# Expert-retrieval stage of a hybrid trunk layer: routing spread over pairs of rows, gate exponentials one turn ahead, chunk sums finished inside the next chunk's first turn

**Profile.** How to read it: one execution, slowest core, us unless ns; L and a number is a source line. 1 busy time by engine, 2 the same in 40 slices (tenths; PEclk the granted TensorE clock), 3 DMA queues, 4 the chain that set the end, 5 groups by cost and what they waited for, 6 DMA issues and landing times.

```text
span 3324.9 us, 44012 instructions
## 1 busy us (share of the span) xinstructions
PE 2788.3 (84%) x15826; PEld 1586.0 (48%) x15826; DVE 1886.5 (57%) x4200; ACT 790.3 (24%) x1700; POOL 855.0 (26%) x812
## 2 busy tenths in 40 slices
PE   6989989898999999888898967777777777877776
PEld 4756665676666666665343423333333333323322
DVE  1018977544333333235777578786776577665554
ACT  2113333014222222132123122222212221222122
POOL 0000000000000000001333444445444544455552
PEclk8999997999999999799999988889898999899999
DMA  5202230211111111066898999999999999999997
GB/s 200 63 36 86 99 107 15 95 51 48 33 33 33 33 33 36 12 229 247 341 358 344 360 378 387 403 380 416 379 413 408 421 387 411 409 421 413 420 420 288
DMA packets 139461, 801.73 MB, mean 241 GB/s; under 512 B 15543, under 2 KB 26551, under 8 KB 53912
## 3 DMA queue, kind: packets, MB, share of 16 engines
q0 software_dynamic: 92160, 671.13, 49.6%
q1 hardware_dynamic: 47128, 128.24, 11.3%
HBM read 785.42 MB, written 13.89 MB: 240 GB/s over the span
## 4 chain that ended last, share of the span: by engine, by line
DMA 20%; PE 13%; DVE 10%; issue 6%; POOL 3%; ACT 2%; POOLq 0%; DVEq 0%; ACTq 0%; SPq 0%; PEldq 0%
DMA pr_rows<-in_p_uv,pr_now 18%; PE pr_psy L2576 9%; DVE pr_rows L2851 4%; POOL pr_rows L2471 3%; PE pr_pss L2544 2%; DMA pr_mg<-gate_scratch 1%; PE pr_pss L2522 1%; PE pr_pss L2530 1%; DVE pr_top_i L2770 1%; DMA pr_w<-in_w_branch 1%; ACT pr_diag L2656 1%; DVE pr_top L2767 1%; ACT pr_act L2651 1%; DVE pr_weight L2861 0%; DVE pr_best_i L2770 0%
## 5 line engine op out<-in xcount | busy, mean ns | idle before, releaser
L2576 PE MATMUL pr_psy<-pr_rows,pr_diag 128*128 128x512 f32 x2432 | 1174.5, 637 | 348.6 <-ACT pr_diag L2656 343.9
L2471 POOL DMA_INDIRECT pr_rows<-in_p_uv,pr_now x640 | 761.0, 1189 | 938.1 <-PE pr_psy L2576 824.8
L2576 PEld LDWEIGHTS pr_psy<-pr_rows,pr_diag 128*128 128x128 f32 x2432 | 479.3, 203 | 1034.3 <-issue 656.7
L2851 DVE CUSTOM_DVE_ANT_0 pr_rows<-pr_rows,h_tok 128x1024 f32<-128x1024 f32 x384 | 465.5, 1225 | 257.3 <-DMA pr_rows<-in_p_uv,pr_now 255.3
L2851 DVE CUSTOM_DVE_ANT_0 pr_rows<-pr_rows,pr_part 128x1024 f32<-128x1024 f32 x256 | 308.7, 1224 | 124.4 <-DMA pr_rows<-in_p_uv,pr_now 121.7
L1858 POOL TENSOR_TENSOR yT<-rw_sys,rw_bmask 128x128 f32<-128x128 f32 x40 | 18.1, 453 | 1311.5 <-DVE rw_sys L1957 1311.5
L2651 ACT ACTIVATE pr_act<-pr_dot 128x2 f32<-128x2 f32 x320 | 65.0, 203 | 1110.3 <-DVEq L2855 1110.2
L1363 PE MATMUL rw_gate_ps<-hT,rw_gate_w 128*128 128x320 f32 x768 | 268.7, 472 | 2.8 <-ACT rw_gate L1352 2.8
L2656 ACT ACTIVATE pr_diag<-con,pr_weight 128x128 f32<-128x128 f32 x640 | 222.1, 394 | 107.5 <-DVE pr_weight L2861 104.8
L1363 PEld LDWEIGHTS rw_gate_ps<-hT,rw_gate_w 128*128 128x128 f32 x768 | 133.3, 194 | 58.4 <-issue 16.8
L423 PE MATMUL hg_ps<-hT,hg_w 128*128 128x320 f32 x512 | 140.5, 438 | 13.7 <-DMA hg_w<-in_w_in 13.7
(11 more groups left out here) (432 smaller groups left out, 3311.4 us busy)
## 6 DMA issues: line engine op xcount, KB each, us to landing
hg_ada_w<-in_w_ada SPq DMA_DIRECT2D x16, 1024.0 KB, 5.1
rw_gate_w<-in_w_in SPq DMA_DIRECT2D x24, 512.0 KB, 4.2
pr_rows<-in_p_uv,pr_now POOLq DMA_INDIRECT x640, 11.9
st_ada_w<-in_w_ada SPq DMA_DIRECT2D x4, 2048.0 KB, 17.6
hg_w<-in_w_in SPq DMA_DIRECT2D x16, 512.0 KB, 3.6
rw_w<-in_w_in SPq DMA_DIRECT2D x15, 512.0 KB, 3.7
gate_scratch<-rw_gate SPq DMA_DIRECT2D x24, 320.0 KB, 4.2
mg_w<-in_w_branch SPq DMA_DIRECT2D x12, 512.0 KB, 8.7
```

Of the source, the lines that this page charges most:

```text
L2471: nc.gpsimd.indirect_dma_start(out=rows[:, r].rearrange("p u d -> p (u d)"), out_offset=None, in_=A["p_uv"], in_offset=bass.IndirectOffset ...
L2576: last = nc.tensor.matmul(ps_y[:, c % 2, a], diag[:, r], rows[:, r, 1, a * 512:(a + 1) * 512], start=(first and r == 0), stop=False, skip_ ...
L2851: nc.vector.tensor_tensor_reduce(out=rows[:, r, 0], in0=rows[:, r, 0], in1=h_tok[c % 2], scale=1.0, scalar=0.0, op0=ALU.mult, op1=ALU.add, ...
```

**Starting point.**

- time, median of 3 runs: 3322.05 us (3319.78 to 3334.97)
- profiled execution: 3326.72 us, span 3324.9 us
- busy in the span: PE 84%, VectorE 57%, ScalarE 24%, POOL 26%
- gathers (pool queue): 640, 671.13 MB, 49.6% of the DMA engines' span
- the stage with the gathers: first issued at 1542.9 us, last at 3288.2 us

**Computes.**

```python
def block(hb):                                     # 128 tokens
    q = (hb @ lp['p_wq']).reshape(P_BLOCK, P_HEADS, 2, P_KEY_DIM // 2)
    s1 = jnp.einsum('thd,nd->thn', q[:, :, 0], lp['p_key1'])
    s2 = jnp.einsum('thd,nd->thn', q[:, :, 1], lp['p_key2'])
    v1, i1 = lax.top_k(s1, P_TOPK)
    v2, i2 = lax.top_k(s2, P_TOPK)
    cand = (v1[..., :, None] + v2[..., None, :]).reshape(P_BLOCK, P_HEADS, P_TOPK * P_TOPK)
    sc, ci = lax.top_k(cand, P_TOPK)
    expert = (jnp.take_along_axis(i1, ci // P_TOPK, axis=-1) * P_NKEYS
              + jnp.take_along_axis(i2, ci % P_TOPK, axis=-1))
    gate = jax.nn.softmax(sc.astype(jnp.float32), axis=-1)
    act = jax.nn.gelu(jnp.einsum('td,thkd->thk', hb, u_tab[expert]))
    return jnp.einsum('thk,thkd->td', gate * act, v_tab[expert])
# x = x + g2 * block(h) for each block; then rms_norm(x) * final gain
```

**Change tried.** The routing's steps, which stood in lumps behind whole turns, are cut finer (two lists in a step instead of four, four heads instead of all) and dealt out behind every batch of two rows. The exponentials and the normalising of the next part's gates move into the turn before the one that uses them. The copy of the old chunk's sums, its transposes, and the next chunk's scores with their copy move from between two chunks into the new chunk's first turns; the exponential, copies and transposes stand in the middle of a turn, after its second batch. In the last turn of all, the last two rows are batches of their own, and the copy, transposes, residual, squares and output of the last chunk go by halves. Batches had two rows before too.

```diff
...
+        def next_part(c, i):
+
+            return PART_AT.get((c, i + 1) if i + 1 < TURNS else (c + 1, 0))
+
+        LAST = [slice(0, 2), slice(2, 4), slice(4, 6), slice(6, 7), slice(7, 8)]
         EARLY = 12
...
-                def turn(c, i, first):
+                def turn(c, i, first, y_of=None):
                     g = i + c * TURNS
                     for r in range(RING):
+                        if r == RING // 2 and y_of is not None:
+                            pe.wait_ge(y_taken, y_of + 1)
+                            transposes(y_of, lambda k: y_tok[:, k * P:(k + 1) * P], t_done)
...
-                    turn(c, 0, True)
+                    turn(c, 0, True, c - 1 if c else None)
+                    if 1 <= c < NCH - 1:
+                        scores(c + 1)
...
-                    pe.wait_ge(y_taken, c + 1)
-                    transposes(c, lambda k: y_tok[:, k * P:(k + 1) * P], t_done)
+                def last_sums(c):
+
+                    for a in range(2):
+                        pe.wait_ge(half_taken, a + 1)
+                        for k in range(4):
+                            o = slice((4 * a + k) * P, (4 * a + k + 1) * P)
+                            last = nc.tensor.transpose(ps_y[:, c % 2, a, k * P:(k + 1) * P], y_tok[:, o], K.ident)
+                        last.then_inc(half_t, 1)
+                    for a in range(2):
+                        pe.wait_ge(half_sq, a + 1)
+                        for k in range(4 * a, 4 * a + 4):
+                            last = nc.tensor.matmul(ps_y[:, c % 2, 0, 0:P], K.ones, sq_f[:, k], start=(k == 0),
+                                                    stop=(k == KD - 1))
+                    last.then_inc(fin_sum, 1)
 
                 scores(0)
                 for i in range(EARLY):
                     task("branch", i)
                 for c in range(NCH):
-                    if 1 <= c < NCH - 1:
-                        scores(c + 1)
                     combine(c)
-                final_sums(NCH - 1)
+                last_sums(NCH - 1)
...
-                def turn(c, i, first=False):
+                def turn(c, i, first=False, between=None):
                     g = i + c * TURNS
                     for b in range(PER):
+                        if b == PER // 2 and between is not None:
+                            between()
...
+                def last_turn(c):
+                    g = TURNS - 1 + c * TURNS
+                    for b, o in enumerate(LAST):
+                        act.wait_ge(dots_done, g * PER + b + 1)
+                        nc.scalar.activation(act8[:, o], dot8[:, o], ACT.Gelu_apprx_tanh).then_inc(gelu_done, 1)
+                        act.wait_ge(w_done, g * PER + b + 1)
+                        for r in range(o.start, o.stop):
+                            act.wait_ge(v_used, (g - 1) * RING + r + 1)
+                            nc.scalar.activation(diag[:, r], K.ident, ACT.Copy,
+                                                 scale=weight[:, r:r + 1]).then_inc(diag_done, 1)
 
...
+                softmax(0)
                 for i in range(TURNS):
-                    if (0, i) in PART_AT:
-                        softmax(PART_AT[0, i])
-                    turn(0, i, i == 0)
+                    def between(i=i):
+                        if next_part(0, i) is not None:
+                            softmax(next_part(0, i))
+                        if i == 13:
+                            take_tok(1)
+                            take(1)
+                    turn(0, i, i == 0, between)
...
-                take_y(0)
-                softmax(PART_AT[1, 0])
-                turns(1, 0, 3)
+                def last_y(c):
+
+                    act.wait_ge(y_done, c + 1)
+                    act.wait_ge(t_done, c)
+                    for a in range(2):
+                        o = slice(a * 512, a * 512 + 512)
+                        nc.scalar.activation(y_tok[:, o], ps_y[:, c % 2, a], ACT.Copy).then_inc(half_taken, 1)
+                    act.wait_ge(fin_sum, c)
+                    for a in range(2):
+                        act.wait_ge(half_added, a + 1)
+                        ks = slice(4 * a, 4 * a + 4)
+                        nc.scalar.activation(sq_f[:, ks], x3[:, ks, c * P:(c + 1) * P], ACT.Square).then_inc(half_sq, 1)
+                    final_root(c)
+
+                turn(1, 0, between=lambda: take_y(0))
+                turns(1, 1, 3)
                 take_tok(2)
-                turn(1, 3)
-                softmax(PART_AT[1, 4])
+                turn(1, 3, between=lambda: softmax(PART_AT[1, 4]))
                 final_squares(0)
                 turns(1, 4, 7)
                 take(2)
-                turns(1, 7, 10)
-                softmax(PART_AT[1, 10])
+                turns(1, 7, 9)
+                turn(1, 9, between=lambda: softmax(PART_AT[1, 10]))
                 final_root(0)
-                turns(1, 10, TURNS)
-                take_y(1)
+                turns(1, 10, TURNS - 1)
+                turn(1, TURNS - 1, between=lambda: softmax(PART_AT[2, 0]))
                 for c in range(2, NCH):
-                    softmax(PART_AT[c, 0])
-                    if c + 1 < NCH:
-                        take(c + 1)
-                    turns(c, 0, 3)
+                    turn(c, 0, between=lambda: take_y(c - 1))
+                    turn(c, 1, between=(lambda: take(c + 1)) if c + 1 < NCH else None)
+                    turn(c, 2)
                     if c + 1 < NCH:
                         take_tok(c + 1)
                     final_squares(c - 1)
                     turns(c, 3, 10)
                     final_root(c - 1)
-                    turns(c, 10, TURNS)
-                    take_y(c)
-                final_squares(NCH - 1)
-                final_root(NCH - 1)
+                    turns(c, 10, TURNS - 1)
+                    if c + 1 < NCH:
+                        turn(c, TURNS - 1, between=lambda: softmax(PART_AT[c + 1, 0]))
+                    else:
+                        last_turn(c)
+                last_y(NCH - 1)
...
-                    blocks = [lists[b:b + 4] for b in range(0, len(lists), 4)]
-                    return [(wide * (3 - h), lambda h=h, b=b: step(h, b)) for b in blocks for h in range(2)]
+                    n = 2
+                    blocks = [lists[b:b + n] for b in range(0, len(lists), n)]
+                    each = (12, 8) if wide else (8, 5)
+                    return [(len(b) * each[h], lambda h=h, b=b: step(h, b)) for b in blocks for h in range(2)]
...
-                    n = (hs.stop - hs.start) // 2
-                    return [(n, lambda: same(a, hs)), (n, lambda: of_top(a, hs)), (n, lambda: total(a, hs))]
+                    parts = [slice(h, min(h + 4, hs.stop)) for h in range(hs.start, hs.stop, 4)]
+                    return [(3 * (o.stop - o.start), lambda step=step, o=o: step(a, o))
+                            for o in parts for step in (same, of_top, total)]
...
+                        if after_batch is not None:
+                            after_batch(b)
...
+                def last_turn(c):
+                    g = TURNS - 1 + c * TURNS
+                    flat_gate = gate[:, c % 3].rearrange("p h k -> p (h k)")
+                    for b, o in enumerate(LAST):
+                        for r in range(o.start, o.stop):
+                            dve.wait_ge(rows_in[r], 16 * (g + 1))
+                            nc.vector.tensor_tensor_reduce(out=rows[:, r, 0], in0=rows[:, r, 0], in1=h_tok[c % 2],
+                                                           scale=1.0, scalar=0.0, op0=ALU.mult, op1=ALU.add,
+                                                           accum_out=dot8[:, r:r + 1]).then_inc(u_used, 1)
+                        dve.wait_ge(u_used, g * RING + o.stop)
+                        dve.sem_inc(dots_done, 1)
+                        dve.wait_ge(gelu_done, g * PER + b + 1)
+                        dve.wait_ge(diag_done, (g - 1) * RING + o.stop)
+                        nc.vector.tensor_tensor(weight[:, o], act8[:, o],
+                                                flat_gate[:, (TURNS - 1) * RING + o.start:(TURNS - 1) * RING + o.stop],
+                                                ALU.mult).then_inc(w_done, 1)
+                        dve.wait_ge(w_done, g * PER + b + 1)
 
                 def residual(c):
...
+                def last_residual(c):
+
+                    for a in range(2):
+                        dve.wait_ge(half_t, a + 1)
+                        for k in range(4 * a, 4 * a + 4):
+                            xs = x3[:, k, c * P:(c + 1) * P]
+                            ins = nc.vector.scalar_tensor_tensor(
+                                out=xs, in0=ps_y[:, c % 2, a, (k % 4) * P:(k % 4 + 1) * P],
+                                scalar=K.mod[:, 5 * KD + k, 1:2], in1=xs, op0=ALU.mult, op1=ALU.add)
+                        ins.then_inc(half_added, 1)
```

(48 more changed lines are left out.)

**Effect.** New time over old: 0.9968, so close to no change.

The changed kernel took 3321.0 us as the median of 20 runs, the kernel before 3331.2 us as the median of 20 runs beside them. The ratio is 0.9968 with a 95% interval of 0.9955 to 0.998: about 10 us faster, where 25 us had been forecast.

A forecast was written before the change was run, and what follows sets the result against it. Where the change acts, gather bandwidth at 422 GB/s was the bound, so only starved stretches could be regained: 16 us at boundaries, 5 us from routing and 4 us at the tail, 25 us in all, giving 3297 us, range 3280 to 3314.

The forecast's parts named there:

- The ceiling: Row gathers into the eight-slot ring: in step they run at 422 GB/s, DMA engines full, which the change cannot lower.
- The chunk boundaries: ScalarE's copies, table loads and exponential starve the ring there; moving them gives about 4 us at each of four, 16 us.
- the stretch of 371 GB/s: A 40 us window taken to hold a chunk boundary after the 10.54 us slot wait; 4.8 us lost against 422 GB/s.
- The end: Last two rows' products, final scale, residual, squares and sums, partly run earlier or by halves: 4 us gained.
- The step that failed: Routing in lumps at turn ends, spread by batches: same work, blocks less, small link cost; 5 us gained over all chunks.
- The way to miss that the forecast named: Copies, table loads and TensorE's wait starve the ring half a turn later; only the tail shows, 3318 us; "same" had 0.28.

**Why the prediction was wrong in size.**

The forecast was 3297 us, 25 us less than the kernel's 3322 us; the kernel became about 10 us faster (ratio 0.9968, 0.9955 to 0.998). The main cause of the small outcome is that the change pays back in chunk 0 a good part of what it gains later: with the routing of chunk 0 alone put back behind whole turns, the otherwise changed kernel took 3300.7 us, 0.9908 of the kernel before (0.9879 to 0.9937), which is about 31 us faster.

- **The ceiling was read rightly.** Where the ring of gathered rows was in step, it moved 422 GB/s before and 421 GB/s after, and the change gained where it had been below: chunks 1 to 4 rose from a mean of 407 to 415 GB/s.
- **The chunk boundaries were sized about rightly.** The forecast was 16 us from moving the old chunk's sums, copies and exponential off the boundary. With all routing left behind whole turns, chunks 1 to 4 took 1297.0 us for 1311.9 us: 14.9 us less. The stretch with a boundary went from 371 to 420 GB/s. The routing's finer steps were in that kernel too, so the 14.9 us are not shown to be the boundaries' alone. (The forecast took the stretch of 371 GB/s for the boundary after the one with the stall of 10.54 us. It is the same boundary; the sum stays as it was.)
- **The end was sized somewhat low.** From the last gather issued to the end of the span it was 36.7 us before and 30.5 us after: 6.2 us where 4 us had been estimated.
- **The step that failed is the routing.** The forecast said that routing spread behind pairs of rows is the same work that blocks less, worth 5 us over all chunks. It took one stretch of a later chunk (363 GB/s with VectorE busy 34.4 of 40 us) for all of them, and had no term for chunk 0. In chunks 1 to 4 the spread is worth 10.0 us (1297.0 to 1287.0 us). In chunk 0 it costs 13 to 18 us. From the first dot product of chunk 0 to that of chunk 1 it was 406.4 us before, 419.8 us after and 402.0 us with that chunk's routing put back behind the turns. It was 421.8 us in the kernel before with nothing but chunk 0's routing spread, which as a whole became about 24 us slower (ratio 1.0071, 1.0049 to 1.0093). So over all chunks the spread cost some us instead of giving 5.
- **Why chunk 0 is different.** Between its turns TensorE does products for the merge and the projections (13.9 us behind the first turn), in order behind the turn's last rows, and VectorE's branch steps free the buffers of the gate loads that the next turns wait for. Routing behind a turn ran in the shadow of these. Routing inside the turn pushes them back: from the first dot product to TensorE's first merge product it was 24.05 us for 16.45 us, the branch steps came 44.8 us for 36.6 us after the first dot product, and VectorE then stood 18.56 us for 12.15 us. With the same lumps after the second pair of rows and not the fourth, chunk 0 took 418.1 us for 402.0 us, so the place alone costs 16.1 us.
- **The way to miss that the forecast named did not happen.** The copies and table loads were to starve the ring half a turn later; the stretch with the boundary moved 419 GB/s in the changed kernel, and the pool's longest wait for a used slot after chunk 0 fell from 11.1 to 5.5 us.
- **What stays open.** The stages of the two traces add up to 17.5 us less (chunk 0 13.4 us more, chunks 1 to 4 24.7 us less, the end 6.2 us less), while the 20 runs of each say about 10 us. Each trace is one execution, and those of the changed kernel lay between 3310 and 3336 us; the other 7 us have no cause shown. Nor is it separated how much of the 10.0 us in chunks 1 to 4 comes with TensorE's granted clock, which rose from 0.94 to 0.98 of full speed there when the routing was spread.

The Trainium skill, in its page "Perfetto Trace Analysis", section "Optimization Strategy", says that a kernel may have regimes with different most-contended engines, and that gaps are to be read within the regime of interest. The traces agree that the regimes differ, though the DMA share is the largest in both: in the kernel before, TensorE was busy for 348.4 of 406.4 us (86%) in chunk 0 with a DMA share of 0.90, and for 1000.9 of 1311.9 us (76%) behind it with a DMA share of 0.99. Spreading the routing lost 13 to 18 us in one and gained 10 us in the other.

**What to carry to other kernels.**

Before cutting a lump of side work into pieces, look at what runs while it lasts: a lump behind the end of a turn may be free because another engine's long work, started by that end, covers it, and the pieces inside the turn hold that start back (24.05 for 16.45 us until it began here). Size a spread separately for each stage that has other work between its turns. Work at a boundary of an otherwise full transfer ring was worth moving by half a turn here: the stretch with a boundary went from 371 to 420 GB/s. And cut two traces at an event behind which the change acts: 5.4 us that the trace of the changed kernel lost ahead of chunk 0's first dot product are not the change's.

**What the runs showed of the hardware.**

The ring hid an interruption of ScalarE: two table loads of 1.28 us and an exponential of 0.31 us in the middle of a turn began at 2318.8 us, and the 40 us from 2320 us on still moved 419 GB/s with a DMA share of 1.01.

Gathers of 128 rows of 8 KB from HBM ran at 421 GB/s for 200 us on end on one core (the changed kernel from 3060 to 3260 us). The Trainium skill, in "DMA: Bandwidth & Descriptors", section "Where 436 GB/s comes from", says that about 358 GB/s binds transfers between HBM and SBUF, and beside it that its 16 MB transfer reached 425 GB/s. The trace here agrees with the second figure (421 GB/s) and exceeds the first, so for one core the measurement decides.
